# Sample chunk of an RWKV-7 layer: masks ahead of the bonus terms, masked rows in their own space, states turned by full transposes, masked V on GpSimd

**Profile.** How to read it: one execution, slowest core, us unless ns; L and a number is a source line. 1 busy time by engine, 2 the same in 40 slices (tenths; PEclk the granted TensorE clock), 3 DMA queues, 4 the chain that set the end, 5 groups by cost and what they waited for, 6 DMA issues and landing times.

```text
span 1921.5 us, 37806 instructions
## 1 busy us (share of the span) xinstructions
PE 1755.9 (91%) x17342; PEld 1606.6 (84%) x17342; DVE 799.2 (42%) x1141; ACT 588.7 (31%) x985; POOL 63.4 (3%) x79
## 2 busy tenths in 40 slices
PE   7999998789778999999999899878878999999995
PEld 6677777679678999999999799756467999999994
DVE  4546224455444444234433565343125543144433
ACT  4325024323354311222213422445435221212122
POOL 0000015110000000000000000100000000000000
PEclk9999999989888999999999999979988999999998
DMA  8211130020224243554422521342831322332111
GB/s 293 81 66 66 42 100 4 3 58 4 88 83 159 87 158 131 174 186 139 136 76 71 171 72 50 134 132 79 218 119 52 89 73 76 103 88 82 56 51 49
DMA packets 208815, 187.42 MB, mean 98 GB/s; under 512 B 13976, under 2 KB 199448, under 8 KB 207504
## 3 DMA queue, kind: packets, MB, share of 16 engines
q1 hardware_dynamic: 205440, 170.74, 29.0%
q0 software_dynamic: 3216, 14.26, 2.2%
HBM read 170.72 MB, written 41.13 MB: 110 GB/s over the span
## 4 chain that ended last, share of the span: by engine, by line
PE 64%; ACT 4%; DVE 3%; issue 1%; POOL 0%; DVEq 0%; ACTq 0%; POOLq 0%
PE banks L768 52%; PE banks L1353 3%; PE banks L1113 2%; ACT arena L1648 2%; PE banks L733 1%; PE banks L1220 1%; PE banks L1311 1%; PE banks L1280 1%; PE banks L1238 1%; PE banks L1382 1%; DVE arena_r L2222 0%; DVE arena L2246 0%; ACT arena_r L1788 0%; DVE arena L2266 0%; PE banks L1179 0%
## 5 line engine op out<-in xcount | busy, mean ns | idle before, releaser
L768 PE MATMUL banks<-arena_r 128*128 128x288 f32 x7440 | 1002.0, 297 | 12.9 <-DVE arena_r L2235 12.9
L768 PEld LDWEIGHTS banks<-arena_r 128*128 128x128 f32 x7440 | 996.9, 189 | 14.9 <-issue 13.1
L2222 DVE TENSOR_TENSOR arena_r<-ring,arena_r 128x2048 fp32r<-128x2048 f32 (+2 forms) x84 | 166.8, 1987 | 214.5 <-ACT arena_r L1788 214.5
L1788 ACT ACTIVATE arena_r<-ring 128x2048 fp32r<-128x2048 f32 (+2 forms) x84 | 140.0, 1669 | 199.4 <-PE banks L768 199.3
L719 PE MATMUL banks<-arena,ring 128*128 128x288 f32 (+2 forms) x808 | 199.2, 408 | 0.9 <-ACT mkt L1509 0.7
L719 PEld LDWEIGHTS banks<-arena,ring 128*128 128x128 f32 (+2 forms) x808 | 150.4, 187 | 48.6 <-issue 1.0
L1113 PE MATMUL banks<-consts,arena 128*128 128x128 f32 (+3 forms) x548 | 83.6, 296 | 42.8 <-DVE arena L2269 12.8
L1113 PEld LDWEIGHTS banks<-consts,arena 128*128 128x128 f32 (+3 forms) x548 | 63.4, 153 | 65.3 <-DVE arena L2269 13.3
L1456 ACT ACTIVATE arena<-banks 128x576 f32<-128x576 f32 (+1 forms) x65 | 42.0, 648 | 225.6 <-PE banks L768 109.9
L2302 DVE TENSOR_TENSOR qmem<-banks,qmem 128x576 f32<-128x576 f32 x44 | 33.3, 757 | 168.2 <-PE banks L768 168.1
L1648 ACT ACTIVATE arena<-banks 128x512 f32<-128x512 f32 (+3 forms) x142 | 69.8, 525 | 97.3 <-PE banks L1113 64.4
(11 more groups left out here) (238 smaller groups left out, 1559.7 us busy)
## 6 DMA issues: line engine op xcount, KB each, us to landing
ring<-in_w_ffn_in SPq DMA_DIRECT2D x88, 512.0 KB, 5.2
ring<-in_w_ffn_out SPq DMA_DIRECT2D x32, 704.0 KB, 4.6
out<-in_cache_win_g SPq DMA_DIRECT2D x16, 1016.0 KB, 7.3
ring<-in_a_w_in SPq DMA_DIRECT2D x10, 1024.0 KB, 5.0
arena<-in_cache_win_g SPq DMA_DIRECT2D x80, 128.0 KB, 5.2
arena<-in_cache_mem SPq DMA_DIRECT2D x16, 512.0 KB, 5.1
arena<-in_cache_win_g SPq DMA_DIRECT2D x16, 512.0 KB, 5.3
out<-in_cache_win_g SPq DMA_DIRECT2D x8, 1008.0 KB, 7.7
```

The costliest lines, as they stand in the source:

```text
L768: last = mm(banks[:, s + a, 0:HALF], w[i][:, k, c0:c0 + P], x[j][:, k, a * HALF:(a + 1) * HALF], start=(k == 0 and m == 0), stop=(k == nk ...
L1788: last = f(hi[:, 0:nk * w], ring[:, n % RING, 0:nk * w], ACT.Copy)
L2222: last = v.tensor_tensor(lo, ring[:, n % RING, 0:nk * w], hi.bitcast(F32), ALU.subtract)
```

**Old kernel.**

| what | value |
|---|---|
| time, median of 3 runs (lowest to highest) | 1918.69 us (1917.42 to 1929.69) |
| profiled execution: its own time | 1923.28 us |
| profiled execution: span, mean granted clock | 1921.5 us, 0.965 |
| TensorE (PE) busy | 1755.9 us (91%) |
| VectorE (DVE) busy | 799.2 us (42%) |
| ScalarE (ACT) busy | 588.7 us (31%) |
| GpSimd (POOL) busy | 63.4 us (3%) |
| the chain that ended last: share of PE, ACT, DVE | 64%, 4%, 3% |
| GpSimd's multiply of 128x384 (L662), mean | 1002 ns |
| ScalarE's eviction of a 128x512 bank of turned states (L1627) | 0.60 us |
| six loads of the sample states (L539): issued from, median time to landing | 269.94 us, 5.9 us |
| first turning of sample states on TensorE (L899) | 349.02 us |

**Computes.**

```python
def wkv7_scan(S0, r, w, k, v, kk, a):
    def step(S, inp):
        r_t, w_t, k_t, v_t, kk_t, a_t = inp
        sa = jnp.einsum('bhvk,bhk->bhv', S, -kk_t)
        S = (S * w_t[:, :, None, :] + sa[..., None] * (kk_t * a_t)[:, :, None, :]
             + v_t[..., None] * k_t[:, :, None, :])
        return S, jnp.einsum('bhvk,bhk->bhv', S, r_t)
    xs = tuple(jnp.moveaxis(t, 1, 0) for t in (r, w, k, v, kk, a))
    S, o = lax.scan(step, S0, xs)
    return S, jnp.moveaxis(o, 0, 1)
...
    S, o = wkv7_scan(S0.astype(f32), rh, wh, kh, vh, kk, ah)
    mean = jnp.mean(o, axis=-1, keepdims=True)
    var = jnp.mean(jnp.square(o - mean), axis=-1, keepdims=True)
    o = ((o - mean) * lax.rsqrt(var + LNX_EPS)).reshape(B, T, MIX_WIDTH)
    o = o * W['a_lnx_w'][li].astype(f32) + W['a_lnx_b'][li].astype(f32)
    bonus = jnp.sum(rh * kh * W['a_r_k'][li].astype(f32), axis=-1, keepdims=True) * vh
    o = (o + bonus.reshape(B, T, MIX_WIDTH)) * g.astype(f32)
```

**Modification.** VectorE's list in the sample chunk is put in another order: masks of KK before the bonus terms and the scaling of G, the bonus terms in two parts, the sample queries first. The masked rows of sa get a space of their own and are made as soon as sa is out; the masked rows of V go to GpSimd, into two other free places. The scaling of the states by the decay is done pair by pair, between the additions. The states are loaded by batch, with even and odd batches on the two halves of the partitions, and turned by 128x128 transposes instead of 64x64 matmuls with the identity; the stores are by batch too (eight instead of six each way).

```diff
-        masked_v = [at(A_CL + CM * NB * HD + q * CM * 4 * HD, CM, 4, HD) for q in range(2)]
-        s0_raw = at(A_CL + CM * NB * HD, NB, CM, HD)
+        masked_sa = at(A_CL + CM * NB * HD + CM * 4 * HD, CM, 4, HD)
+        masked_va = [at(o, CM // 2, 4, HD) for o in (A_WK + 10 * CM * C, A_RSTD + 2 * T - CM // 2 * 4 * HD)]
+        s0_raw = at(A_CL + CM * NB * HD, NB // 2, 2 * CM, HD)
...
-                for c in range(CM):
-                    sp.dma_start(s0_raw[:, :, c, :], states[:, :, c, :]).then_inc(s0_in, 16)
+                for b in range(NB):
+                    sp.dma_start(s0_raw[hp(b % 2), b // 2, :, :], I["state_wkv"][0, b].rearrange("h v k -> v h k")).then_inc(s0_in, 16)
...
+            pool.wait_ge(turned_out, 3)
+            for c in range(CM):
+                ins = nc.gpsimd.tensor_tensor(masked_rows(0, c), over(prep[0][2][:, c, :], 4), each(const("of_batch"), HD), ALU.mult)
+            ins.then_inc(v_rows_masked, 1)
             pool.wait_ge(st_out, CM)
...
-                    for b in range(NB):
-                        for i in range(2):
-                            last = turned_head(bank + c % 2, b * HD, src(b, c, i), i)
+                    for b2 in range(NB // 2):
+                        last = nc.tensor.transpose(banks[:, bank + c % 2, b2 * P:(b2 + 1) * P], flat(src(b2, c)), ident)
...
-                    pe.wait_ge(masked_ready, 4)
+                    pe.wait_ge(masked_ready, 3)
+                    pe.wait_ge(v_rows_masked, 1)
...
+            spread_queries(att[0]["qs"][0], qmem[:, :, :]).then_inc(qs_ready, 1)
+            inverse_step(3, SAMPLE, 0)
             for buf, x in ((o_buf[0], A), (on_buf[0], K)):
...
             ins.then_inc(tokens_scaled, 1)
-            for lev in range(SAMPLE_LEVELS):
-                inverse_step(3, SAMPLE, lev)
-            spread_queries(att[0]["qs"][0], qmem[:, :, :]).then_inc(qs_ready, 1)
-            for c in range(CM):
-                v.scalar_tensor_tensor(BON[:, c, :], BON[:, c, :], vec[:, c, LNX_B:LNX_B + 1], G[:, c, :], ALU.add, ALU.mult)
-            for c in range(CM):
-                ins = v.tensor_scalar(G[:, c, :], G[:, c, :], vec[:, c, LNX_W:LNX_W + 1], None, ALU.mult)
-            link(ins)
+            inverse_step(3, SAMPLE, 1)
+            scale_bonus((0, 1))
+            inverse_step(3, SAMPLE, 2)
             dve.wait_ge(s0_t, CM)
...
             intra_of(0)
             for n, j in enumerate(order):
                 if not n:
+                    scale_bonus(range(2, CM))
+                    for c in range(CM):
+                        ins = v.tensor_scalar(G[:, c, :], G[:, c, :], vec[:, c, LNX_W:LNX_W + 1], None, ALU.mult)
+                    link(ins)
                     dve.wait_ge(u_psum, 1)
                     mask_batches(R)
+                    dve.wait_ge(sa_sb, 1)
+                    mask_rows(sa_buf)
                     dve.wait_ge(o_psum, 1)
-                    dve.wait_ge(sa_sb, 1)
-                    mask_rows(masked_v[0], prep[0][2])
-                    mask_rows(masked_v[1], sa_buf)
                     for c in range(CM):
-                        ins = v.tensor_tensor(s0t[:, c], s0t[:, c], each(decay_end[:, c, 8:16], HD), ALU.mult)
-                    ins.then_inc(s0_scaled, 1)
-                    dve.wait_ge(s0_scaled, 1)
-                    for c in range(CM):
+                        s = s0t[:, c].rearrange("p (g b) v -> p g (b v)", g=2)
+                        v.tensor_tensor(s0t[:, c], s0t[:, c], each(decay_end[:, c, 8:16], HD), ALU.mult).then_inc(s0_scaled, 1)
+                        dve.wait_ge(s0_scaled, c + 1)
                         dve.wait_ge(dsm_psum, c + 1)
-                        s = s0t[:, c].rearrange("p (g b) v -> p g (b v)", g=2)
                         v.tensor_tensor(s, banks[:, 2 * (c % 2):2 * (c % 2) + 2, 0:256], s, ALU.add).then_inc(dsm_free, 1)
```

More of the change, by code:

```diff
@@ L283, in trunk, with masked_rows @@
         masked_t = at(A_CL + CM * NB * HD, CM, NB, 32)
-        masked_v = [at(A_CL + CM * NB * HD + q * CM * 4 * HD, CM, 4, HD) for q in range(2)]
-        s0_raw = at(A_CL + CM * NB * HD, NB, CM, HD)
+        masked_sa = at(A_CL + CM * NB * HD + CM * 4 * HD, CM, 4, HD)
+        masked_va = [at(o, CM // 2, 4, HD) for o in (A_WK + 10 * CM * C, A_RSTD + 2 * T - CM // 2 * 4 * HD)]
+        s0_raw = at(A_CL + CM * NB * HD, NB // 2, 2 * CM, HD)
+        def masked_rows(q, c):
+            return masked_sa[:, c] if q else masked_va[c // (CM // 2)][:, c % (CM // 2)]
         o_buf = [wk(8), at(A_CL + 2 * CM * NB * HD, CM, C)]
@@ L467, in trunk @@
         s0_in, s0_t, s0_ready = sem("s0_in"), sem("s0_t"), sem("s0_ready")
-        masked_ready, tokens_scaled = sem("masked_ready"), sem("tokens_scaled")
+        masked_ready, tokens_scaled, v_rows_masked = sem("masked_ready"), sem("tokens_scaled"), sem("v_rows_masked")
         turned, turned_out = sem("turned"), sem("turned_out")
@@ L536, in layer0_inputs @@
                 sp.wait_ge(tile_ready, END_V)
-                states = I["state_wkv"][0].rearrange("b (c h) v k -> (h v) b c k", h=2)
-                for c in range(CM):
-                    sp.dma_start(s0_raw[:, :, c, :], states[:, :, c, :]).then_inc(s0_in, 16)
+                for b in range(NB):
+                    sp.dma_start(s0_raw[hp(b % 2), b // 2, :, :], I["state_wkv"][0, b].rearrange("h v k -> v h k")).then_inc(s0_in, 16)
                 sp.wait_ge(st_out, CM)
-                sp.wait_ge(states_stored, 16 * CM)
+                sp.wait_ge(states_stored, 16 * NB)
                 memory_rows(0, 0)
@@ L662, in _ @@
                 nc.gpsimd.tensor_tensor(inv_level[i], inv_all[i], over(consts[:, a:a + C], CM), ALU.mult).then_inc(inv_m, 1)
+            pool.wait_ge(turned_out, 3)
+            for c in range(CM):
+                ins = nc.gpsimd.tensor_tensor(masked_rows(0, c), over(prep[0][2][:, c, :], 4), each(const("of_batch"), HD), ALU.mult)
+            ins.then_inc(v_rows_masked, 1)
             pool.wait_ge(st_out, CM)
-            for c in range(CM):
-                pool.dma_start(O[8][0].rearrange("b (c h) v k -> (h v) b c k", h=2)[:, :, c, :],
-                               s0_raw[:, :, c, :]).then_inc(states_stored, 16)
+            for b in range(NB):
+                pool.dma_start(O[8][0, b].rearrange("h v k -> v h k"), s0_raw[hp(b % 2), b // 2, :, :]).then_inc(states_stored, 16)
             pool.wait_ge(st_out, CM + 1)
@@ L964, in turn_states @@
                         pe.wait_ge(free, c - 1)
-                    for b in range(NB):
-                        for i in range(2):
-                            last = turned_head(bank + c % 2, b * HD, src(b, c, i), i)
+                    for b2 in range(NB // 2):
+                        last = nc.tensor.transpose(banks[:, bank + c % 2, b2 * P:(b2 + 1) * P], flat(src(b2, c)), ident)
                     last.then_inc(ready, 1)
             def first_states(some):
-                turn_states(0, lambda b, c, i: s0_raw[hp(i), b, c, :], s0_t, s0_ready, some)
+                turn_states(0, lambda b2, c: s0_raw[:, b2, 2 * c:2 * c + 2, :], s0_t, s0_ready, some)
             inverse_first(3, SAMPLE)
-            pe.wait_ge(s0_in, 16 * CM)
+            pe.wait_ge(s0_in, 16 * NB)
             pe.wait_ge(inv_x, STEP_AT[4, LEVELS - 1])
@@ L1078, in _ @@
                                     last = mm(banks[hp(i), 2 * (c % 2) + g, 0:256], tok[t0:t0 + 32, c, :],
-                                              masked_v[q][t0:t0 + 32, c, :, :].rearrange("p b v -> p (b v)"), start=(q == 0), stop=(q == 1))
+                                              masked_rows(q, c)[t0:t0 + 32].rearrange("p b v -> p (b v)"), start=(q == 0), stop=(q == 1))
                         last.then_inc(dsm_psum, 1)
                     pe.wait_ge(dsm_free, CM)
-                    turn_states(4, lambda b, c, i: s0t[hp(i), c, b, :], st_t, st_out)
+                    turn_states(4, lambda b2, c: s0t[:, c, 2 * b2:2 * b2 + 2, :], st_t, st_out)
                     pe.wait_ge(st_out, CM)
@@ L1626, in _ @@
                         act.wait_ge(st_t, c + 1)
-                        f(s0_raw[:, :, c, :], banks[:, 4 + c % 2, :].rearrange("p (b k) -> p b k", b=NB), ACT.Copy).then_inc(st_out, 1)
+                        f(s0_raw[:, :, 2 * c:2 * c + 2, :].rearrange("p b h k -> p b (h k)"),
+                          banks[:, 4 + c % 2, :].rearrange("p (b k) -> p b k", b=NB // 2), ACT.Copy).then_inc(st_out, 1)
                     prepare(1)
@@ L2034, in spread_queries, with scale_bonus @@
                 return ins
+            def scale_bonus(some):
+                for c in some:
+                    v.scalar_tensor_tensor(BON[:, c, :], BON[:, c, :], vec[:, c, LNX_B:LNX_B + 1], G[:, c, :], ALU.add, ALU.mult)
+            spread_queries(att[0]["qs"][0], qmem[:, :, :]).then_inc(qs_ready, 1)
+            inverse_step(3, SAMPLE, 0)
             for buf, x in ((o_buf[0], A), (on_buf[0], K)):
@@ L2056, in mask_batches, with mask_rows @@
```

(4 more changed lines are left out.)

**Effect.** New time over old: 0.9918, so faster.

| what | before | after |
|---|---|---|
| time, median of 20 runs each, side by side (lowest to highest) | 1925.76 us (1914.03 to 1938.80) | 1910.65 us (1899.06 to 1921.12) |
| ratio of after to before, 95% interval | | 0.9918 (0.9900 to 0.9936) |
| profiled execution: its own time, span, mean granted clock | 1923.28 us, 1921.5 us, 0.965 | 1910.08 us, 1908.3 us, 0.963 |

A forecast was written before the change was run, and what follows sets the result against it. TensorE was taken to bound the kernel, twice standing still for VectorE in the sample chunk. The terms 7 + 4 + 2.5 + 2 - 1 gave 14.5 us saved, forecast 1904 us, between 1899 and 1912.

The forecast's parts named there:

- 7 us from the first wait: Sample chunk, before the products with the states: about 7 us of TensorE's 7.61 us wait for VectorE go.
- 4 us from the second wait: Sample chunk, before the state update: about 4 us of TensorE's 4.21 us wait for masked rows go.
- The bonus terms ... move under TensorE's products, which take longer than the part that moves: Sample chunk: bonus terms and scaling of G, 4.46 and 2.66 us, hide under TensorE's products; gives the first wait's 7 us.
- 1 us lost in the update by scaling between the additions: State update: scaling the states between the additions makes VectorE pace it, losing about 1 us.
- 2.5 us from the turning: First and last turning of the states: about 1 us from the first, about 1.5 us from the last.
- 2 us from the clock: Products and update: clock at 0.86 and 0.66 after the waits; without them 2 us come back.
- Transfers by batch cost nothing: State loads: all land long before use, so by-batch transfers should cost nothing.
- The time saved is kept: Stages behind the sample chunk: they are TensorE's own, so the saved time is kept.
- The way to the other side: Around the products: GpSimd's masks and VectorE slow each other, TensorE waits at low clock, all given back: 1919 us.

The follow-up runs named there:

- the waits filled: Kernel before, plus 46 and 30 transposes of the identity that nothing reads, in TensorE's waits of 7.61 and 4.21 us; ratio 0.9989 (0.9953 to 1.0024).

**Why the prediction was right, and where it was not.**

The main cause: in the sample chunk TensorE stood idle for VectorE, and the change takes those waits away. 7.61 us of waiting ahead of the products with KK fell to 0.71, and 4.21 us ahead of the state update to nothing. The stretch from the sample chunk's inverse to the first turning for the next chunk took 60.86 us before and 44.51 after, 16.35 less. With VectorE's order alone changed it shortened by 8.99 us, and the kernel's ratio was 0.9943 (0.9911 to 0.9975). With the masked rows alone it shortened by 4.58 us. With the whole change but the new turning it took 47.86 us, so the turning adds 3.35 us to 13.00 for the two others. The kernel's ratio of 0.9918 (15.8 us) agrees with the 16.35 us read from the stretch. That split rests on the stretch in one execution of each kernel: the kernel's time shows the whole and the order alone, but not the masked rows alone (0.9992, 0.9956 to 1.0029) nor the turning alone (0.9995, 0.9961 to 1.0029).

Point by point:

- **7 us from the first wait, by moving the bonus terms and the scaling of G behind the masks of KK: right.** Preparation and wait shortened by 6.89 us.
- **4 us from the second wait, by masking sa under the outputs and V on GpSimd: right.** The wait of 4.21 us went. Outputs and wait together shortened by only 3.05, because the outputs ran at a granted clock of 0.76; with the masked rows alone they ran at 1.00 and the same stage shortened by 4.38.
- **"The bonus terms ... move under TensorE's products, which take longer than the part that moves": wrong.** In the kernel before, the six products with KK took 6.8 us, the first three at a clock of 0.50, and the part that moves about 5.6 us (4.46 + 2.66 less the two terms put earlier). At 1.00 the six products take 5.1 us, and beside GpSimd the part that moved took 3.83 + 2.65 = 6.48 us. So the masks of R behind it, which the outputs need, came 1.1 us late, and TensorE's wait for them grew from 0.79 to 1.88 us. Most of that is GpSimd: with GpSimd idle the part took 5.66 us and the wait was 0.93 us (the order alone) and 1.04 us (the whole change with V masked by VectorE). A faster TensorE has less cover to offer; that has to be worked out at the clock that it will have.
- **1 us lost in the update by scaling between the additions: the wrong sign.** The update shortened from 11.00 to 8.62 us. VectorE did pace it, with waits of 0.21 us at each of the last pairs, but it began to add after 0.69 us of scaling and not after 3.69, and the clock stood at 1.00 where it had been 0.60. With the old scaling, and the order alone changed, the update took 9.08 us at 0.84: most of this gain is the clock, the new scaling gives about half a microsecond.
- **2.5 us from the turning: too small.** 1.47 + 1.98 = 3.45 us in the two stages; 3.35 us when it alone was taken out of the whole.
- **2 us from the clock: about the size, but not a thing by itself.** With VectorE's lists left as they were and TensorE kept busy in its waits by work that nothing reads, the products ran at 1.00 and the stretch shortened by 0.94 us only. In the update the faster TensorE waited 2.33 us for VectorE, and the clock fell behind that wait.
- **Transfers by batch cost nothing: right.** TensorE never waited for the states; eight issues took 9.51 us where six had taken 8.87, long before.
- **The time saved is kept: right, as far as was measured.** The kernel's 15.8 us agree with the 16.35 of the stretch. In the two profiled executions 13.2 us were left at the end; 2.6 us went to a lower granted clock in the cached attention, which the change does not touch.
- **The way to the other side, GpSimd and VectorE in each other's way: a true mechanism, too small to turn the result.** With V masked on VectorE the four bonus terms took 3.00 us in place of 3.83, and the wait behind them was 0.84 us shorter. With the masked rows alone, where the old order let GpSimd's masks fall on terms that TensorE waited for, GpSimd added 2.14 us to that wait.

The sum was 14.5 us and the stretch shows 16.35. Sorted as the sum was: 10.0 us from the waits (7.61 to 0.71 and 4.21 to nothing, less the 1.09 that the wait for the masks of R grew by), where I had 11; 3.45 from the turning, where I had 2.5; and 2.9 from products, outputs and update that run faster, where I had 1 (2 for the clock, less 1 for the pacing). The errors point both ways and in part cancel, which is luck.

The time itself, 1910.65 us, is 6.65 us above the 1904 us that I named, though more was saved than I had summed. The 1904 us started from 1918.69 us, the median of the first three runs; over twenty runs beside the kernel after, the kernel before took 1925.76 us. From there 14.5 us less is 1911.3. That the time still fell inside the range, 1.35 us below its upper end of 1912, owes something to luck.

**What to carry to other kernels.**

Where an engine in order holds another back, look first for work in its list that nobody waits for, and move it behind what is waited for; here that was more than half of what the stretch gained and cost no instruction. Work out the cover for moved work at the speed that the covering engine will have once it no longer waits. Before work is handed to GpSimd, see whether VectorE has a gap for it (5.42 us here, for 2.05 us of masks), and what VectorE does at that time.

**What the runs showed of the hardware.**

GpSimd's multiplies of 128x256 and VectorE slowed each other. `scalar_tensor_tensor` with two inputs in SBUF took 0.81 us alone and up to 1.16 us beside them. With the masked rows alone the first three of six `tensor_scalar` on 128x576 took 0.86 us beside GpSimd, the last three 0.51 without it. GpSimd's own took 0.61 us beside VectorE's multiplies of products in PSUM by a constant mask, 1.13 beside the `scalar_tensor_tensor` and 0.82 beside the `tensor_scalar`. The multiplies of products in PSUM (0.56 us each) took the same time with GpSimd busy or idle. The Trainium skill, SBUF — State Buffer, section "Who interferes with whom", says that a VectorE instruction with two SBUF inputs contends with a GpSimd instruction that reads SBUF, and one with at most one SBUF input outside the two-port modes does not. The bonus terms and the masks from PSUM agree; that the scaling of G runs in a two-port mode is not shown by any run here.

The granted clock fell to 0.50, which is the level of 1.2 GHz, at different places in kernels that do the same there. In the outputs it fell behind a wait of 1.88 us (the whole change) and of 0.93 us (the order alone), but stayed at 1.00 behind one of 1.04 us (V masked by VectorE). With the turning alone and with the waits filled it fell in the preparation already, behind waits of 0.96 and 0.68 us after which the other kernels kept 1.00. One fall cost 1.2 us in the outputs (7.16 us in place of 5.95) and 2.6 us in the cached attention (the same 48 matmuls took 7.29 us at 0.61 in the mean and 4.69 at 1.00), a stage that the change does not touch. Differences of that size between single executions are not to be put down to a change.
